# A hybrid recurrent and mixture-of-experts layer: expert weights loaded in whole rows with permuted tokens, and a prologue and a head loop in another order

### What does this kernel compute?

```python
mx = split(silu(c) @ w_mod + b_mod, 6)              # shift, scale, gate: mixer, then experts
hx = modulate(rmsnorm(x, norm1_g), mx[0], mx[1])    # same for ctx, with c_ctx
# 8 heads: projections of hx by w_in; per head, in two directions,
#   branch A: conv, gates a, i (sigmoid), linear scan      -> ya
#   branch B: HGRN2 chunk scan (keys, queries, decays)     -> yb
x = x + mx[2] * ((sigmoid(ga) * (ya_g @ w_proj_a) + sigmoid(gb) * (yb_g @ w_proj_b)) @ w_out)
t = modulate(rmsnorm(x, norm2_g), mx[3], mx[4])
# top-1 group of 4, top-2 of its 8 experts; 32 experts in all
for e in range(32):
    y = y + cw[:, e] * ((silu(t @ w1[e]) * (t @ w3[e])) @ w2[e])   # 1024 -> 512 -> 1024
out = rmsnorm(x + mx[5] * y, final_g)
```

### Which lines change?

Four things are changed together.

1. *Expert weights.* `w1`, `w3` and `w2` are viewed so that partition p holds neighbouring rows of the matrix (8p to 8p + 7 of w1 and w3, 4p to 4p + 3 of w2), and a load is one contiguous row of 16 KB per partition. The contraction order of the products thus changes. To match it, ScalarE writes `xn` in permuted channel order, the vector engine writes `gm` in permuted order, and the scale and shift of `xg_out` come from `mod_pk`, which eight small matmuls (`spread` and `turned`) and a copy permute during routing.
2. *Prologue.* ScalarE's queue issues the twelve small loads. The blocks of `w_mod` go in the order 0, 2, 1, 3. TensorE multiplies the first block before it turns tokens, and turns the tokens in two halves between the blocks. Scales are formed in two steps, after two blocks and after four: channel tiles 0 to 3 are modulated by the vector engine after the first step, 4 and 5 by ScalarE and 6 and 7 by the vector engine after the second.
3. *Head loop, vector engine.* `ratios(0)` comes after `levels(1)`, then `evacuate(0)`, the addition to `modB`, `evacuate(1)`, `ratios(1)` and the scans.
4. *Head loop, ScalarE.* The two square roots come after the gates `og` and `ga`.

```diff
--- before.py
+++ after.py
+PRO_ORDER = (0, 2, 1, 3)
...
+        spread = at(A_T + 11264, 240)
+        turned = at(A_T + 11504, KT, 2 * 8)
+        mod_pk = at(A_T + 11632, 2, KT)
...
-        w1_v, w3_v, w2_v = (w[0].rearrange("e (k p) n -> e p k n", p=P) for w in (w1, w3, w2))
+        w1_v, w3_v, w2_v = (w[0].rearrange("e (p k) n -> e p (k n)", p=P) for w in (w1, w3, w2))
...
-            sp.dma_start(wpro[0], wm_v[:, :, 0:512]).then_inc(S("pro_in0"), 16)
...
-                sp.dma_start(prows[r0:r0 + 8 * n, 0, :], v.rearrange("a (h n) -> (a h) n", n=P)).then_inc(S("par_in"), 16)
...
+            for i in PRO_ORDER:
                 sp.dma_start(wpro[i], wm_v[:, :, 512 * i:512 * i + 512]).then_inc(S(f"pro_in{i}"), 16)
...
+            def pro_rows(n):
+                i = PRO_ORDER[n]
+                pe.wait_ge(S(f"pro_in{i}"), 16)
+                mod_rows(bank[2 + n], wpro[i]).then_inc(S("pro_rows"), 1)
+            def pro_sums(n):
+                i = PRO_ORDER[n]
+                pe.wait_ge(S("pro_part"), n + 1)
+                return mod_sums(bank[6 + n // 2][:, 8 * i:8 * i + 8], 2, wpro[i][:, 0, :])
             pe.wait_ge(S("csil_out"), 1)
-            for i in range(5):
-                if i < 4:
-                    pe.wait_ge(S(f"pro_in{i}"), 16)
-                    mod_rows(bank[2 + i], wpro[i]).then_inc(S("pro_rows"), 1)
-                if i > 0:
-                    pe.wait_ge(S("pro_part"), i)
-                    ins = mod_sums(bank[6][:, 8 * i - 8:8 * i], 2, wpro[i - 1][:, 0, :])
-            ins.then_inc(S("pro_mm"), 1)
+            pro_rows(0)
+            turn_tokens(0, 4)
+            pro_sums(0)
+            pro_rows(1)
+            turn_tokens(4, KT)
+            pro_sums(1).then_inc(S("pro_rows"), 1)
+            pro_rows(2)
+            pro_rows(3)
+            pe.wait_ge(S("par_copy"), 1)
+            pro_sums(2)
+            pro_sums(3).then_inc(S("pro_mm"), 1)
...
+            for k in range(KT):
+                i = mm(bank[6][:, 0:2 * 8], spread[:, 112 - 16 * k:240 - 16 * k], turned[:, k, :],
+                       start=k == 0, stop=k == KT - 1)
+            i.then_inc(S("rt_mm"), 1)
...
+                act.dma_start(prows[r0:r0 + 8 * n, 0, :], v.rearrange("a (h n) -> (a h) n", n=P)).then_inc(S("par_in"), 16)
...
+            rows_part(0)
+            tokens_out(0, 4)
+            rows_part(1)
+            tokens_out(4, KT)
+            rows_part(2)
+            rows_part(3)
+            i = modulate(2, 4, 6)
...
-                for d in range(2):
-                    act.wait_ge(S("w_out"), this(h, d))
-                    A(tz[d], tz[d], ACT.Sqrt, scale=2.0).then_inc(S("sqrt_out"), 1)
                 act.wait_ge(S("og_mm"), this(h))
                 act.wait_ge(S("yb_out"), last(h))
                 A(sog, PJ[1][:, 0:T], ACT.Silu).then_inc(S("og_out"), 1)
                 A(s_ga[:, h, :], PJ[1][:, T:], ACT.Sigmoid).then_inc(S("ga_out"), 1)
+                for d in range(2):
+                    act.wait_ge(S("w_out"), this(h, d))
+                    A(tz[d], tz[d], ACT.Sqrt, scale=2.0).then_inc(S("sqrt_out"), 1)
...
-                A(xn[:, t, :], x1[:, t, :], ACT.Identity, scale=rstd[:, t:t + 1]).then_inc(S("xn_out"), 1)
+                A(xn[:, t, :].rearrange("q (k p) -> q p k", p=P), x1[:, t, :].rearrange("q (p k) -> q p k", p=P),
+                  ACT.Identity, scale=rstd[:, t:t + 1]).then_inc(S("xn_out"), 1)
...
+            A(mod_pk.rearrange("p a b -> p (a b)"), bank[6][:, 0:2 * 8], ACT.Copy).then_inc(S("x1T_out"), 1)
...
-                          scale=aff2[:, kt:kt + 1], bias=modB[:, 8 + kt:9 + kt])
+                          scale=mod_pk[:, 1, kt:kt + 1], bias=mod_pk[:, 0, kt:kt + 1])
...
-            for k in range(3, KT):
...
+            for step, k0 in ((1, 0), (2, 4)):
+                if step == 1:
+                    dve.wait_ge(S("pro_rows"), 3)
+                else:
+                    dve.wait_ge(S("pro_mm"), 1)
...
+                for k in range(k0 + k0 // 2, k0 + 4):
+                    for s in range(2):
+                        i = ts(h_ct[:, k, EDGE + T * s:EDGE + T * s + T], h_ct[:, k, EDGE + T * s:EDGE + T * s + T],
+                               aff1[:, s, k:k + 1], modA[:, k, s:s + 1], ALU.mult, ALU.add)
...
-                ratios(0)
                 prods(0)
                 forget(1)
                 logs(1)
                 levels(0)
-                ratios(1)
                 prods(1)
                 levels(1)
+                ratios(0)
+                evacuate(0)
+                dve.wait_ge(S("mod_mm"), this(h))
+                tt(modB[:, bass.ds(h * 4, 4)], OB[:, 0:4], par2[:, bass.ds(h * 4 + 16, 4)], ALU.add).then_inc(S("mod_out"), 1)
+                evacuate(1)
+                ratios(1)
                 scans(0)
                 scans(1)
...
-                evacuate(0)
-                dve.wait_ge(S("mod_mm"), this(h))
-                tt(modB[:, bass.ds(h * 4, 4)], OB[:, 0:4], par2[:, bass.ds(h * 4 + 16, 4)], ALU.add).then_inc(S("mod_out"), 1)
-                evacuate(1)
...
+            for n, v in enumerate((modB[:, 8:16], aff2[:])):
+                i = tt(turned[:, :, 8 * n:8 * n + 8], octet[:].unsqueeze(1).to_broadcast([P, KT, 8]),
+                       v.unsqueeze(2).to_broadcast([P, KT, 8]), ALU.mult)
+            i.then_inc(S("rt_prep"), 1)
...
-                    tt(gm, sh, VY[:], ALU.mult).then_inc(S("gm"), 1)
+                    by_row = lambda v: v.rearrange("s (p f) -> s p f", f=F // P)
+                    tt(gm.rearrange("s (f p) -> s p f", p=P), by_row(sh), by_row(VY[:]), ALU.mult).then_inc(S("gm"), 1)
...
```

More of the change, by code:

```diff
@@ L463, in _ @@
                 inputs(1)
+            pool.wait_ge(S("inter_mm"), this(HEADS - 1, 1))
+            pool.memset(spread, 1.0).then_inc(S("consts"), 1)
+            pool.wait_ge(S("consts"), 4)
+            keep(spread, 8 * 112, [[-8, 240]], 1).then_inc(S("consts"), 1)
+            pool.wait_ge(S("consts"), 5)
+            keep(spread, 7 - 8 * 112, [[8, 240]], -1).then_inc(S("consts"), 1)
         @block.tensor
@@ L481, in _, with turn_tokens @@
             pe.transpose(bank[7][:, P:P + 64], prows[0:64, 1, :], ident[0:64, 0:64]).then_inc(S("par_T"), 1)
-            for k in range(KT):
-                if k == 0:
-                    pe.wait_ge(S("xs_out"), 4)
-                if k >= 2:
-                    pe.wait_ge(S("tok_copy"), k - 1)
-                for t in range(4):
-                    i = pe.transpose(PJ[k % 2][:, P * t:P * t + P], tok[:, t, P * k:P * k + P], ident[:])
-                i.then_inc(S("tok_T"), 1)
+            def turn_tokens(first, end):
+                for k in range(first, end):
+                    if k == 0:
+                        pe.wait_ge(S("xs_out"), 4)
+                    if k >= 2:
+                        pe.wait_ge(S("tok_copy"), k - 1)
+                    for t in range(4):
+                        i = pe.transpose(PJ[k % 2][:, P * t:P * t + P], tok[:, t, P * k:P * k + P], ident[:])
+                    i.then_inc(S("tok_T"), 1)
             def mod_rows(dst, w):
@@ L744, in up @@
                         i = mm(acc[SLOTS * b:SLOTS * b + SLOTS, :], xg[:, k, SLOTS * b:SLOTS * b + SLOTS],
-                               wslot(kind, b, j)[:, k, :], start=k == 0, stop=k == KT - 1)
+                               wtile(kind, b, j)[:, k, :], start=k == 0, stop=k == KT - 1)
                 return i
@@ L817, in _ @@
             A = act.activation
+            r0 = 0
+            for v, n in rows:
+                act.dma_start(prows[r0:r0 + 8 * n, 0, :], v.rearrange("a (h n) -> (a h) n", n=P)).then_inc(S("par_in"), 16)
+                r0 += 8 * n
+            act.dma_start(prows[0:48, 1, :], b_mod[0].rearrange("(h n) -> h n", n=P)).then_inc(S("par_in"), 16)
+            act.dma_start(prows[48:56, 1, :], c[0].rearrange("(h n) -> h n", n=P)).then_inc(S("par_in"), 16)
+            act.dma_start(prows[56:64, 1, :], c_ctx.rearrange("(h n) -> h n", n=P)).then_inc(S("par_in"), 16)
             for t in range(4):
@@ L832, in _, with rows_part, tokens_out, modulate @@
             A(par[:, V_LBV, :], spt[:, 3, 0:8], ACT.Sigmoid).then_inc(S("sp1"), 1)
[L834 to L847 removed]
+            def rows_part(n):
+                act.wait_ge(S("pro_rows"), n + 1 + n // 2)
+                A(wpro[PRO_ORDER[n]][:, 0, :], bank[2 + n][:], ACT.Copy).then_inc(S("pro_part"), 1)
+            def tokens_out(first, end):
+                for k in range(first, end):
+                    act.wait_ge(S("tok_T"), k + 1)
+                    A(h_ct[:, k, EDGE:], PJ[k % 2][:], ACT.Copy).then_inc(S("tok_copy"), 1)
+            def modulate(step, first, end):
+                act.wait_ge(S("aff1_out"), step)
+                act.wait_ge(S("tok_copy"), KT)
+                for k in range(first, end):
+                    for s in range(2):
+                        i = A(h_ct[:, k, EDGE + T * s:EDGE + T * s + T], h_ct[:, k, EDGE + T * s:EDGE + T * s + T],
```

(6 more changed lines are left out.)

59 lines of the change are left out of this document (26 added, 33 removed).

### What did one profiled run look like?

How to read it: one execution, slowest core, us unless ns; L and a number is a source line. 1 busy time by engine, 2 the same in 40 slices (tenths; PEclk the granted TensorE clock), 3 DMA queues, 4 the chain that set the end, 5 groups by cost and what they waited for, 6 DMA issues and landing times.

```text
span 1124.5 us, 14079 instructions
## 1 busy us (share of the span) xinstructions
PE 1042.8 (93%) x5167; PEld 627.6 (56%) x5168; DVE 330.7 (29%) x793; ACT 374.0 (33%) x668; POOL 62.7 (6%) x107
## 2 busy tenths in 40 slices
PE   2899999999999999999997999999999999999994
PEld 1568686868686868688855444444443334334432
DVE  2245454554554545452214111001101011110013
ACT  5263637373737373730013222222221122122212
POOL 1011111010101010100000000000000000000000
PEclk9899999999989999989997999999999999999997
DMA  9945252525352525208892999999999999999980
GB/s 343 284 112 169 84 168 84 168 84 168 84 168 84 168 84 149 75 8 265 266 396 93 334 380 392 392 394 395 395 395 395 394 392 392 393 395 395 395 337 37
DMA packets 197136, 284.13 MB, mean 253 GB/s; under 512 B 6336, under 2 KB 100736, under 8 KB 197120
## 3 DMA queue, kind: packets, MB, share of 16 engines
q1 hardware_dynamic: 197120, 283.92, 72.4%
HBM read 282.86 MB, written 1.05 MB: 252 GB/s over the span
## 4 chain that ended last, share of the span: by engine, by line
SPq 28%; PE 23%; DMA 2%; DVE 2%; issue 1%; ACT 1%; DVEq 0%; ACTq 0%
SPq L380 28%; PE bank L744 6%; PE bank L474 5%; PE bank L752 3%; PE bank L686 2%; DMA arena<-in_w 2%; PE bank L736 2%; PE bank L762 2%; DVE arena L1411 0%; PE bank L668 0%; PE bank L783 0%; ACT arena L1009 0%; PE bank L696 0%; DVE arena L1241 0%; DVE arena L1422 0%
## 5 line engine op out<-in xcount | busy, mean ns | idle before, releaser
L474 PE MATMUL bank<-arena 128*128 128x256 f32 (+3 forms) x1792 | 405.8, 383 | 5.6 <-DVE arena L1088 5.2
L474 PEld LDWEIGHTS bank<-arena 128*128 128x128 f32 x1792 | 301.2, 192 | 97.6 <-issue 66.9
L744 PE MATMUL bank<-arena 128*64 128x512 f32 x1024 | 231.6, 606 | 14.9 <-DMA arena<-in_w 13.6
L744 PEld LDWEIGHTS bank<-arena 128*64 128x64 f32 x1024 | 74.9, 139 | 168.7 <-issue 153.5
L752 PE MATMUL bank<-arena 128*64 128x512 f32 x512 | 113.4, 595 | 0.0
L995 ACT ACT_TABLE_LOAD x16 | 20.5, 1283 | 214.7 <-PE bank L744 214.7
L1411 DVE TENSOR_TENSOR arena<-arena,bank 128x512 f32<-128x512 f32 x16 | 11.0, 687 | 274.8 <-PE bank L744 274.8
L1415 DVE COPY arena<-bank 128x512 f32<-128x512 f32 x32 | 22.1, 692 | 170.5 <-PE bank L752 170.5
L752 PEld LDWEIGHTS bank<-arena 128*64 128x64 f32 x512 | 35.3, 137 | 65.9 <-issue 64.0
L736 PE MATMUL bank<-arena 128*128 128x128 f32 x544 | 65.8, 281 | 0.6 <-DVE arena L1377 0.6
L736 PEld LDWEIGHTS bank<-arena 128*128 128x128 f32 x544 | 64.2, 197 | 0.7 <-DVE arena L1377 0.7
(11 more groups left out here) (268 smaller groups left out, 909.0 us busy)
## 6 DMA issues: line engine op xcount, KB each, us to landing
arena<-in_w SPq DMA_DIRECT2D x96, 2048.0 KB, 19.7
arena<-in_w_in SPq DMA_DIRECT2D x72, 512.0 KB, 5.1
arena<-in_w_mod SPq DMA_DIRECT2D x12, 2048.0 KB, 8.1
arena<-in_w_proj_a SPq DMA_DIRECT2D x8, 512.0 KB, 4.4
arena<-in_w_proj_b SPq DMA_DIRECT2D x8, 512.0 KB, 5.5
arena<-in_w_out SPq DMA_DIRECT2D x2, 2048.0 KB, 9.7
arena<-in_x SPq DMA_DIRECT2D x4, 512.0 KB, 5.1
arena<-in_ctx SPq DMA_DIRECT2D x2, 512.0 KB, 6.5
```

Source lines behind the costliest of these rows:

```text
L474: i = mm(dst, w(k), rhs(k), start=k == 0, stop=k == KT - 1)
L744: i = mm(acc[SLOTS * b:SLOTS * b + SLOTS, :], xg[:, k, SLOTS * b:SLOTS * b + SLOTS], wslot(kind, b, j)[:, k, :], start=k == 0, stop=k == K ...
```

### How fast was the old version?

| | before |
|---|---|
| median of 3 runs | 1124.39 us (1121.32 to 1124.71) |
| the profiled execution: its own time | 1126.62 us |
| the profiled execution: its span, first to last instruction | 1124.5 us |
| TensorE busy | 1042.8 us (93%) |
| vector engine busy | 330.7 us (29%) |
| ScalarE busy | 374.0 us (33%) |
| GpSimd busy | 62.7 us (6%) |
| bytes moved, mean rate over the span | 284.13 MB, 253 GB/s |
| mean granted clock of TensorE | 0.968 of full speed |

### What was predicted before the run?

Bounds: TensorE with its waits and low clock in the head loop, the weight stream from the eighth expert pair. 5.1 + 23.6 + 15.8 - 0.3 = 44.2 off 1126.62 gives 1082.4, less 2.2 for the median: 1080 us, range 1069 to 1096.

### Faster or slower?

The kernel now needs 3.9% less time.

| | before | after |
|---|---|---|
| median, timed side by side | 1123.82 us (1121.32 to 1124.71) | 1079.43 us (1078.98 to 1081.71) |
| ratio after to before, 95% interval | | 0.9613 (0.9592 to 0.9634) |
| the profiled execution: span | 1124.5 us | 1077.5 us |
| mean granted clock of TensorE | 0.968 | 0.985 |

The kernel is 44.4 us faster; forecast were 1080 us and a range of 1069 to 1096.

The account below looks back on a forecast made before the run.

Parts of the forecast that it names:

- A, prologue: Prologue: small loads on ScalarE's queue and reordered blocks win 5.1 us, bounds 2 and 6.5.
- The step that names the last block as what is late next: Prologue: the last weight block lands at 32.3, its product, copy and sums follow, TensorE done at 36.5; 3.9 us won.
- The gap: Prologue: TensorE's wait of 5.20 us for modulated tokens shrinks by 1.2 us.
- B, head loop: Head loop: the wait at L560 goes (11.1 us) and the low clock with it (12.5); 23.6 us, bounds 11 and 24.
- The step on what moves later: Head loop: square roots, scans and `ya` end near 268, before the head-end reciprocal; ScalarE's square queues behind the second square root.
- C, expert weights: Expert stage: 16 KB rows return 21.1 us, strided `gm` costs 5.3; 15.8 us won, bounds 0 and 21.
- The linear price per row: Weight loads: 10.3 ns per row plus 74.6 per 2 KB, so 607 ns for 16 KB, 432 GB/s.
- Routing: Routing: strided token writes cost 0.3 us; eight small products and the copy hide in TensorE's 4.92 us wait for the selection.
- The stream that keeps its rate: Rival, expert stage: wider rows bring nothing, a pair stays at 31.93 us, C worth about 1 us; 1095 us, chance 0.12.
- The clock that does not come back: Rival, head loop: low stretches come from the sparse products before L560, B is 11.1; 1092 us, chance 0.08.
- A new wait in the head: Rival, head loop: vector engine reaches the evacuation over 0.8 us late, TensorE waits, B is 0; 1104 us, chance 0.03.
- The slower case: Rival, expert stage: 16 KB rows run below 2 KB rows; at 350 GB/s about 1156 us, chance 0.06.

Follow-up runs that it names:

- the ten traces: Profiled executions of the changed kernel and nine follow-up runs that keep its new prologue; four start the head loop between 39.15 and 39.91 us, six between 41.30 and 42.35.
- the run: Changed kernel with the up-products over half of their contraction, 16 KB weight rows kept: 29.38 us a pair, 428 GB/s.
- the four widths: Changed kernel with the up-products' contraction halved, weight rows of 16, 8, 4 and 2 KB (w2: 4 KB): 29.38, 29.83, 30.72 and 31.93 us a pair.

### Why was the prediction right, step by step?

- **A, prologue: 5.1 forecast, 6.2 measured** (45.58 to 39.42), and 3.2 to 6.4 over the ten traces with this prologue. The step that names the last block as what is late next held: it ended TensorE's wait at 31.84, forecast 32.3, and TensorE was done at 35.65, forecast 36.5. The gap was mis-sized: 1.2 off 5.20 forecast, 1.4 measured, as ScalarE's four instructions (2.07 us) and the vector engine's four (1.52) run side by side. The issues on ScalarE cost nothing that is seen, as said: behind them TensorE still waits for the last block. What the prediction did not separate is that the queue alone brings 5.1; and it put the clock behind TensorE's wait for the last block at nothing, which costs 2 to 3 us in six of the ten traces. That after's own trace is one of the other four is luck.
- **B, head loop: 23.6 forecast, 25.0 measured** (from the loop's first product to the wait ahead of the routing's second logits: 592.95 - 45.58 before, 561.75 - 39.42 after). The wait is gone, the heads are 53.32 apart (forecast 53.4), the clock is 1.00. The vector engine had the bank free 0.7 us ahead of TensorE's need; forecast 0.8. Mis-sized were the first head, which won 2.1 us (49.73 to 47.63 from the loop's start to L560 and L584) and stood in the sum with its wait of 1.39 alone, and the seven distances between heads, which won 20.0 where 19.1 were forecast. The size holds for the profiled execution of before, with its low stretch in six heads; with the order undone in the changed kernel it is 21.4 in the trace and 18.1 in the medians. The step on what moves later was right for the reciprocal, and it missed the 0.62 at the loop's end, where TensorE waits for `ya`, now later in the vector engine's order (0.39 for another tile before). ScalarE's square was placed rightly behind the second square root; that this holds only because the gates went ahead of both was not said, and is worth nearly all of B (22.5 of 25.0 in the loop).
- **C, expert weights: 15.8 forecast, 16.1 measured** (from the first `up` of the stage to the last `down`: 494.5 to 478.4 us). The pair came out at 29.89 (forecast 29.9), `gm` at 1.03 us (forecast 1.0). The Trainium skill, "Advanced Engine Details and Errata", SBUF Cachelines, asks for at least two hits on a line and does not set writes apart; the row of `gm` agrees, 688 ns plain and 1029 strided for the same 512 elements. The linear price per row, from two rows of before, gave 432 GB/s; the run has 428. 10.3 ns a row was forecast, 9.2 to 9.4 measured.
- **Routing: -0.3 forecast, 0 measured.** The eight products (L748, 3.57 us as a group) lie in the wait for the selection, as said. From the second logits to the first product of the ranks it is 7.40 us (561.75 to 569.15), 7.39 before; from there to the first `up` 10.69, 10.70 before. The strided `xn` costs nothing that is seen.
- **The sum** was 44.2, and the terms as measured are 6.2 + 25.0 + 16.1 = 47.3, against 47.0 between the two spans. So the sum was 3 us short. That 1080 still met 1079.4 is because 2.2 us were taken off for the median: the profiled execution of before lay above the median of its kernel, and that of after (1078.98) at its own. Executions of before span 1108.9 us at a mean clock of 0.979 to 1128.5 at 0.964. The correction was right for before; that it made up for most of a short sum is chance.
- **The range.** Its lower end, 1069, does not follow from the terms given for it: without the cost of `gm` and with the full A the sum gives 1073. The upper bound of 435 GB/s has no row behind it; the two rows used, without a price per row, would give 439. The result rests on neither.
- **The rivals.** The stream that keeps its rate (1095) would have been right without the wide rows: that run gave 1094.64. The clock that does not come back (1092) is out: the sparse products ahead of the wait are the same in after and the clock stays at 1.00, and with ScalarE's order put back the wait is elsewhere and the low stretch, in every second head, stands behind that one. A new wait in the head (1104) lay nearer than its chance of 0.03 says: without ScalarE's half it comes, at another place, with 1104.74. The slower case (long rows below 2 KB rows) is out by the four widths.

### What carries over to other kernels?

When a wide load is the bound, price its rows: here the time per load was bytes at 435 GB/s and 9.2 to 9.4 ns for each row of an engine on top, so whole rows of 16 KB gave 11% over rows of 2 KB (4.897 instead of 5.421 us a load), and the strided writes that the layout then asked for cost less than that and could be covered by TensorE's own independent products. When one engine's order is changed so that a result comes later, go through the order of every engine that takes it: what counts is what stands behind that wait in its queue, table loads included. And price a small wait of TensorE with the clock behind it: in one and the same execution, a wait of 1.39 us made a head 1.5 us longer where the clock stayed up and up to 4.6 where it fell. Finishing earlier only to wait longer can cost more than it gives, as ahead of the last block of the prologue.

### What was not expected of the hardware?

- The price per row was the same over three doublings, 9.2 to 9.4 ns from 2 KB to 16 KB, and 16 transfer engines reading long rows at equal distances did not disturb each other (428 GB/s).
- A fp32 read in steps of four elements cost TensorE 0.09 us for four transposes (0.66 to 0.75), where the vector engine paid 0.34 us for a strided write of the same tile.
- A wait of 1.83 us in the dense part of the head was followed by 5 us at a mean granted clock of 0.66, so mostly at the 1.2 GHz level instead of 2.4, but only in every second head, while a wait of 0.76 in each pair of the expert stage left the clock at 1.00.
- The same kernel text ahead of the head loop, with waits of 1.5 to 3.4 us for the last block, started that loop anywhere from 39.15 to 42.35 us: the later starts are those where the clock fell behind the wait.
